# Differential attention by single heads, with the next head's projection between its matmuls

## The diff under test

The heads run one at a time, and four PSUM banks belong to projection, four to attention. The stream holds the q, k and v tiles head by head. While a head's attention runs, the next head's projection is issued in pieces of two to five steps (six passes each) between its matmuls; in the last head the pieces are the steps of the first output block. Value products are made once for the first 272 queries (three key tiles) and once for the last 256 (five key tiles), over probabilities that are zero where a query has no key; GpSimd clears their place at the start. The two softmax branches' score passes alternate. The scale -SC2 is put on q, so the softmax shift is a minimum that needs no negation; meta rows and the rest of a unit's probabilities are evicted in one piece. The norm's root is a power on GpSimd over five columns, spread by TensorE, in place of a root on ScalarE and a reciprocal on VectorE.

```diff
...
+        GEMM_BANK = 4 * (P_OUT2 % 2)
+        ATT_BANK = 4 - GEMM_BANK
+        S_BANK, T_BANK, O_BANK = ATT_BANK, ATT_BANK + 2, ATT_BANK + 3
+        HEADS = DIFF_HEADS
...
+        def p_home(part, u):
+            b = u % 5
+            if b == 0:
+                return a_pa(part, 0)[:, :, 0:META]
+            if b < 3:
+                return a_pa(part, 0, b + 1)[:, :, META + P * (b - 1):META + P * b]
+            return a_pb(part, 0, b + 1)[:, :, P * (b - 3):P * (b - 2)]
+        O_A, O_B = ps[:, O_BANK, P:P + QA], ps[:, O_BANK, P:3 * P]
...
+            for n in range(HEADS):
+                pool.wait_ge(s("d_e"), n + 1)
+                pool.tensor_tensor(cols[:, D_ROOT:D_ROOT + 5], cols[:, D_E:D_E + 5], root_w[:, :], ALU.pow).then_inc(s("d_root"), 1)
...
+            def d_bias(n):
+                slope = 2.0 ** (-8.0 * (n + 1) / DIFF_HEADS)
+                dve.tensor_scalar(ssum[:, :], dist[:, :], -slope, None, ALU.mult).then_inc(s("d_bias"), 1)
...
+            def d_min(u, c):
+                n, b = divmod(u, 5)
+                nq, nk, t = unit(u, c)
+                w = u % 3 * 2 + c
...
+                dve.wait_ge(s("d_bias"), n + 1)
+                dve.wait_ge(s("d_s"), 2 * u + c + 1)
+                if u >= 3 and c == 0:
+                    dve.wait_ge(s("d_tr"), u - 2)
+                dve.tensor_tensor_reduce(out=t, in0=scores(u, c), in1=ssum[0:nq, off:off + nk], scale=1.0, scalar=-NEG,
+                                         op0=ALU.add, op1=ALU.min, accum_out=cols[0:nq, D_MIN + w:D_MIN + w + 1]).then_inc(s("d_min"), 1)
...
+                once(dve, "d_rc", u + 1, dve.reciprocal(cols[0:nq, D_RC + w:D_RC + w + 2], cols[0:nq, D_SUM + w:D_SUM + w + 2]))
+                once(dve, "d_m1", u + 1, dve.tensor_scalar(t1, t1, r1, cols[0:nq, 84:85], ALU.mult, ALU.mult))
                 dve.scalar_tensor_tensor(t0, t0, r0, t1, op0=ALU.mult, op1=ALU.add).then_inc(s("d_a"), 1)
...
+                dve.wait_ge(s("d_hi"), u + 1)
+                dve.tensor_tensor(p_home(1, u), p_t(u), p_home(0, u).bitcast(f32), ALU.subtract).then_inc(s("d_lo"), 1)
+            def d_out(n, half):
+                dve.wait_ge(s("d_pv"), 2 * n + half + 1)
+                dst, src = (o_tmp(n)[:, 0:QA], O_A) if half == 0 else (o_tmp(n)[:, QA:T], O_B)
+                dve.tensor_copy(dst, src).then_inc(s("d_o"), 1)
...
+            def q_take(m):
+                dve.wait_ge(ps_full, 2 * P_QKV + 3 * m + 1)
+                dve.scalar_tensor_tensor(qkv_tmp(m, 0), q_tile(3 * m), -SC2, rr[:, 0, :], op0=ALU.mult, op1=ALU.mult).then_inc(ps_free, 1)
...
+            def o_mean(n):
+                dve.wait_ge(s("d_st"), n + 1)
+                dve.tensor_scalar(cols[:, D_E:D_E + 5], ps[:, O_BANK, 0:5], 1.0 / (P * (1 - LAM_INIT) ** 2), EPS / (1 - LAM_INIT) ** 2,
+                                  ALU.mult, ALU.add).then_inc(s("d_e"), 1)
...
+            def o_scale(n):
+                dve.wait_ge(s("d_spread"), n + 1)
+                for a, e, roots in [(0, QA, ps[:, S_BANK, 0:QA]), (QA, T, ps[:, S_BANK + 1, 0:T - QA])]:
+                    dve.scalar_tensor_tensor(o_tmp(n)[:, a:e], o_tmp(n)[:, a:e], smc("subln"), roots, op0=ALU.mult, op1=ALU.mult).then_inc(s("d_n"), 1)
...
+            for n in range(HEADS):
+                m, u = n + 1, 5 * n
+                d_min(u + 1, 0)
+                d_min(u + 1, 1)
+                if n:
+                    d_lo(u - 1)
+                d_mix(u)
+                if n:
+                    d_out(n - 1, 1)
+                v_lo2(n)
+                w_next(B_QKV + (3 * m + 1) // 2 if m % 2 else B_QKV + 3 * m // 2 + 1)
+                d_min(u + 2, 0)
+                d_min(u + 2, 1)
+                if n:
+                    o_mean(n - 1)
+                d_lo(u)
+                d_mix(u + 1)
+                if n:
+                    o_scale(n - 1)
+                if m < HEADS:
+                    q_take(m)
+                d_min(u + 3, 0)
+                d_min(u + 3, 1)
+                d_lo(u + 1)
+                d_mix(u + 2)
+                if n:
+                    o_low(n - 1)
+                if m < HEADS:
+                    qk_lo(m, 0)
+                    if m % 2:
+                        w_next(B_QKV + (3 * m + 3) // 2)
+                d_min(u + 4, 0)
+                d_lo(u + 2)
+                if m < HEADS:
+                    kv_take(m, 1)
+                d_min(u + 4, 1)
+                d_mix(u + 3)
+                d_out(n, 0)
+                if m < HEADS:
+                    qk_lo(m, 1)
+                    d_bias(m)
+                d_lo(u + 3)
+                if m < HEADS:
+                    d_min(u + 5, 0)
+                    d_min(u + 5, 1)
+                d_mix(u + 4)
+                if m < HEADS:
+                    kv_take(m, 2)
+            d_lo(5 * HEADS - 1)
+            d_out(HEADS - 1, 1)
+            o_mean(HEADS - 1)
+            o_scale(HEADS - 1)
+            o_low(HEADS - 1)
             out_tiles(B_OUT2, P_OUT2, NLATE)
...
+            def qkv(count):
+                nonlocal step
+                for _ in range(count):
+                    tau, k = divmod(step, KD)
+                    step += 1
...
+                    for a, e in cuts_of(T):
+                        dst = q_tile(tau)[:, a:e]
+                        zh, zl = z_part(0, k)[:, a:e], z_part(1, k)[:, a:e]
+                        pe.matmul(dst, wh, zh, start=(k == 0), stop=False)
+                        pe.matmul(dst, wh, zl, start=False, stop=False)
+                        last = pe.matmul(dst, wl, zh, start=False, stop=(k == KD - 1))
+                    if k == KD - 1:
+                        last.then_inc(ps_full, 1)
...
+            def out2_first(k):
+                b = B_OUT2
+                if k == 0:
+                    pe.wait_ge(wlo, b + 1)
+                    pe.wait_ge(ps_free, 2 * P_OUT2)
+                pe.wait_ge(s("d_olo"), k + 1)
+                for o in range(2):
+                    at = (o * KD + k) * P
+                    wh, wl = w_hi[:, b % 2, at:at + P], w_lo[:, b % 2, at:at + P]
+                    for a, e in cuts_of(NLATE):
+                        dst = banks(P_OUT2 % 2, o, NLATE)[:, a:e]
+                        zh, zl = late_part(0, k)[:, a:e], late_part(1, k)[:, a:e]
+                        pe.matmul(dst, wh, zh, start=(k == 0), stop=False)
+                        pe.matmul(dst, wh, zl, start=False, stop=False)
+                        last = pe.matmul(dst, wl, zh, start=False, stop=(k == KD - 1))
+                    if k == KD - 1:
+                        last.then_inc(ps_full, 1)
...
+            def d_pass(u, c, x, y, a, e, start, stop):
+                n, b = divmod(u, 5)
+                r = slice(64 * c, 64 * c + 64)
+                q0 = 0 if b == 0 else META + P * (b - 1)
+                dst = across(S_BANK, T)[:, a:e] if b == 4 else ps[:, S_BANK + c, a:e]
+                return pe.matmul(dst, a_qk(x, 0, n % 2)[r, q0:q0 + P], a_qk(y, 1, n % 2)[r, a:e], start=start, stop=stop)
             def d_s(u):
...
+                n, b = divmod(u, 5)
+                nk = unit(u, 0)[1]
+                e = max(nk, 2 * P) if b else nk
+                if b == 0:
+                    pe.wait_ge(s("dq_lo"), 2 * n + 2)
+                if b == 3 and n:
+                    pe.wait_ge(s("d_n"), 2 * n)
+                if u:
+                    pe.wait_ge(s("d_min"), 2 * u)
                 for c in range(2):
...
+                    d_pass(u, c, 0, 0, 0, e, True, False)
+                for c in range(2):
+                    d_pass(u, c, 0, 1, 0, e, False, False)
+                for c in range(2):
+                    d_pass(u, c, 1, 0, 0, e, False, True).then_inc(s("d_s"), 1)
...
+            def d_pv(n, half):
+                if half == 0:
+                    pe.wait_ge(s("dv_lo"), 2 * n + 2)
+                    pe.wait_ge(s("d_lo"), 5 * n + 3)
+                    pe.wait_ge(s("d_o"), 2 * n)
+                    for j in range(3):
+                        last = three(O_A, lambda x: a_dv(x, n % 2, j), lambda x: a_pa(x, j)[:, 0, :], j == 0, j == 2)
+                else:
+                    pe.wait_ge(s("d_lo"), 5 * n + 5)
+                    pe.wait_ge(s("d_o"), 2 * n + 1)
+                    for j in range(5):
+                        last = three(O_B, lambda x: a_dv(x, n % 2, j), lambda x: a_pb(x, j)[:, 0, :], j == 0, j == 4)
                 last.then_inc(s("d_pv"), 1)
...
-            gemm(B_QKV, T, z_ready=z_ready_for(pe, 3))
-            for g in range(GROUPS):
-                b0, p0 = B_QKV + 3 * g, P_QKV + 3 * g
-                if g:
...
-                    sub_stat(g - 1, 4 * ((p0 + 1) % 2))
-                    pe.wait_ge(s("d_root"), 2 * g)
-                gemm(b0 + 1, T, middle=None if g else stat_of(B_QKV, 4, T, 0))
-                gemm(b0 + 2, T)
...
-                d_s(first)
...
-                for u in range(first, first + UG):
-                    if u + 2 < first + UG:
```

(348 more changed lines are left out.)

112 lines of the change are left out of this document (16 added, 96 removed).

## The computation

```python
qkv = jnp.einsum('bld,de->ble', h, w_in)
...
for qs, qe in _query_blocks(L):          # 16 queries, then four blocks of 128
    s = jnp.einsum('bqhcd,bkhcd->bhcqk', q[:, qs:qe], k[:, :qe]).astype(jnp.float32) * scale
    dist = (pos[qs:qe, None] - pos[None, :qe]).astype(jnp.float32)
    bias = -slopes[:, None, None, None] * dist
    s = jnp.where(dist >= 0, s + bias, -jnp.inf)
    p = jax.nn.softmax(s, axis=-1)
    a = (p[:, :, 0] - lam * p[:, :, 1]).astype(v.dtype)
    outs.append(jnp.einsum('bhqk,bkhe->bqhe', a, v[:, :qe]))
o = jnp.concatenate(outs, axis=1)
o = _rmsnorm(o, subln_g) * (1.0 - lam_init)
return jnp.einsum('ble,ed->bld', o.reshape(bsz, L, N_HEADS * V_DIM), w_out)
```

## Where the time went without the edit

| | |
|---|---|
| median of three executions | 2194.26 us (2181.17 to 2195.03) |
| profiled execution | 2186.24 us, span 2184.4 us |
| mean granted TensorE clock | 0.938 |
| TensorE matmul busy | 2028.8 us, 93% |
| TensorE weight load busy | 1762.7 us, 81% |
| VectorE busy | 1100.2 us, 50% |
| ScalarE busy | 693.1 us, 32% |
| GpSimd busy | 160.5 us, 7% |

### Its profile

One profiled execution on the slowest core, in us unless ns is written; L12 is line 12 of the kernel. 1 busy time (PEld: TensorE's weight loads), 2 busy tenths in 40 slices (PEclk: granted clock), 3 DMA queues, 4 the chain that ended last, 5 costly groups with the idle time before them and its releaser, 6 DMA issues.

```text
span 2184.4 us, 27835 instructions
## 1 busy us (share of the span) xinstructions
PE 2028.8 (93%) x11528; PEld 1762.7 (81%) x11528; DVE 1100.2 (50%) x1648; ACT 693.1 (32%) x1009; POOL 160.5 (7%) x117
## 2 busy tenths in 40 slices
PE   7899788999999998888888899999989999999997
PEld 5677676888888777877867899999989977888885
DVE  7474646434434756567653633343365546343344
ACT  4443434222222334234332422232342234132231
POOL 3000013000000120000001300000120022000002
PEclk9996899999999997978968999999999999999998
DMA  4120102222222221101101122222212221222221
GB/s 164 59 96 20 49 20 78 89 104 78 99 94 104 87 80 39 59 20 40 39 20 59 59 97 93 93 85 96 96 58 97 94 93 65 97 97 96 96 89 45
DMA packets 25908, 166.08 MB, mean 76 GB/s; under 512 B 3792, under 2 KB 4048, under 8 KB 6352
## 3 DMA queue, kind: packets, MB, share of 16 engines
q1 hardware_dynamic: 25808, 164.66, 21.3%
HBM read 162.55 MB, written 2.10 MB: 75 GB/s over the span
## 4 chain that ended last, share of the span: by engine, by line
PE 82%; DVE 13%; ACT 3%; issue 1%; DMA 0%; SPq 0%; DVEq 0%
PE ps L296 24%; PE ps L297 24%; PE ps L298 24%; PE ps L1480 3%; DVE z_lo L403 2%; DVE w_lo L278 2%; PE ps L1482 2%; PE ps L1481 2%; DVE ps L452 2%; DVE h L465 1%; DVE sq L1338 1%; ACT w_hi L267 1%; DVE tmp L484 1%; PE ps L1707 1%; PE ps L336 1%
## 5 line engine op out<-in xcount | busy, mean ns | idle before, releaser
L296 PE MATMUL ps<-z_hi,w_hi 128*128 128x512 f32 (+2 forms) x2128 | 725.1, 341 | 63.1 <-DVE z_lo L403 38.7
L297 PE MATMUL ps<-z_lo,w_hi 128*128 128x512 f32 (+2 forms) x2128 | 718.2, 338 | 0.0
L298 PE MATMUL ps<-z_hi,w_lo 128*128 128x512 f32 (+2 forms) x2128 | 716.8, 337 | 0.0
L296 PEld LDWEIGHTS ps<-z_hi,w_hi 128*128 128x128 f32 x2128 | 407.5, 191 | 121.5 <-issue 36.7
L298 PEld LDWEIGHTS ps<-z_hi,w_lo 128*128 128x128 f32 x2128 | 406.9, 191 | 44.3
L297 PEld LDWEIGHTS ps<-z_lo,w_hi 128*128 128x128 f32 x2128 | 407.6, 192 | 42.5 <-issue 0.7
L278 DVE TENSOR_TENSOR w_lo<-w_raw,w_hi 128x2048 fp32r<-128x2048 f32 x152 | 348.1, 2290 | 158.3 <-ACT w_hi L267 158.3
L267 ACT ACTIVATE w_hi<-w_raw 128x2048 fp32r<-128x2048 f32 x152 | 289.8, 1907 | 430.6 <-PE ps L298 424.3
L296 PE MATMUL ps<-arena,w_hi 128*128 128x512 f32 (+2 forms) x1176 | 394.7, 336 | 14.0 <-DVE arena L1346 8.5
L297 PE MATMUL ps<-arena,w_hi 128*128 128x512 f32 (+2 forms) x1176 | 394.6, 336 | 0.0
L298 PE MATMUL ps<-arena,w_lo 128*128 128x512 f32 (+2 forms) x1176 | 393.8, 335 | 0.0
(11 more groups left out here) (244 smaller groups left out, 1645.2 us busy)
## 6 DMA issues: line engine op xcount, KB each, us to landing
w_raw<-wstream SPq DMA_DIRECT2D x152, 1024.0 KB, 4.8
h<-xT SPq DMA_DIRECT2D x8, 256.0 KB, 6.9
out<-h SPq DMA_DIRECT2D x8, 256.0 KB, 2.0
rope_cs<-pT SPq DMA_DIRECT2D x1, 512.0 KB, 5.7
acc<-pos SPq DMA_DIRECT2D x1, 256.0 KB, 2.8
acc<-lam SPq DMA_DIRECT2D x1, 128.0 KB, 8.6
sm<-small SPq DMA_DIRECT2D x1, 86.0 KB, 2.5
h<-metaT SPq DMA_DIRECT2D x1, 64.0 KB, 8.9
```

The costliest lines, as they stand in the source:

```text
L296: pe.matmul(dst, wh, zh, start=(k == 0), stop=False)
L297: pe.matmul(dst, wh, zl, start=False, stop=False)
L298: last = pe.matmul(dst, wl, zh, start=False, stop=(k == nk - 1))
```

## Forecast, written ahead of the run

PE and VectorE, both nearly full in lockstep, bound a head at 30 us. The stage's terms sum to 258 us, saving 367 + 11 - 258 = 120 us, less a few for handover: 2078 us, range 2045 to 2125.

## Timing with the edit

New time over old: 0.9737, so faster.

The changed kernel takes 2132.39 us (median of 4 executions, 2129.2 to 2134.28) against 2191.24 us before: a ratio of 0.9737, with a 95% interval of 0.97 to 0.9774. The gain is 59 us, half of the 116 that were forecast (2194.26 to 2078), and the time is 7 us above the range.

What follows compares the result with a forecast made beforehand.

Steps and rivals of the forecast that it cites:

- the interleaving itself: In the attention stage, two to four projection steps laid into every softmax wait should mostly keep PE at full clock.
- 27 us of reciprocals and some 25 us of small operations: VectorE work said to go from the stage, leaving about 180 us there, 23 a head.
- Half clock everywhere: Rival: short waits hold half clock, 213 us of PE work becomes some 425, kernel about 2262 us; chance 0.05.
- the sum of 258 us for the stage: First projection 18, seven heads 210, last head 22, closing norm 8; contains the first output block, 11 us.
- First projection, 18 us: Opening term of the stage: the first projection, ahead of the heads, claimed to take 18 us.
- Seven heads at 30 us: Heads with projection between their matmuls: PE and VectorE nearly full in lockstep, 30 us each, 210 in all.
- 27 us a head: PE's work in a head: projection 138 us and attention 75 us over eight heads, at 0.12 us a pass.
- the allowance of 3 us a head for lockstep: In each head, PE needs about 27 us, but 30 was taken since PE and VectorE run in lockstep.
- Last head and closing norm, 30 us: End of the stage: last head without projection to fill it 22 us, closing norm 8.

## Looking back

### Why the direction was right and the size wrong

**The main cause of the gain is the interleaving itself.** The next head's projection fills TensorE's waits for the softmax, and that also holds the clock up. With all work of the changed kernel kept, but the projection issued in two lumps a head, the kernel took 2189.48 us, as long as before (ratio 0.9992, 0.9979 to 1.0006). Two heads then cost 89.37 us instead of 71.78: 10.6 us more idle time and 7.0 us more busy time for the same matmuls, at a granted clock of 0.82 instead of 0.93. The prediction gave this reason, and it held.

**The work saved on VectorE was counted as gain, and in the lumped kernel it brought none.** The prediction took away 27 us of reciprocals and some 25 us of small operations. VectorE's busy time in the stage did fall, from 235.6 to 192.0 us. But the lumped kernel, with VectorE at 191.5 us, was no faster than before. In the changed kernel VectorE is busy 43 us of the 72 of two heads, and TensorE's waits are for single results that come late, not for a full VectorE. What the saved work would bring in the old order of the heads was not measured.

**The clock: right in direction.** Half clock everywhere was named as the way to be slower, and did not come: the half-clock time of the stage fell from 150 us (of 380) to 52 (of 319). But the forecast had none left, and ten stretches, 34 us in all, stand in six of the heads. Passes of 264 columns start every 0.12 us at the high level and every 0.22 at the low one. The Trainium skill (TensorE: Matmul & The Clock Gate, section "Back-to-back issue gap") gives the gap of isolated matmuls of N columns as about N / 2.4 + 2.5 ns warm (the high level) and N / 1.2 ns cold (the low one); an estimate from it for 264 columns is 113 and 220 ns. The trace agrees at the low level, and within 10 ns at the high one. Its section "Loop structure matters more than you think" says: "Whether your matmuls stay warm is determined by **your loop nest**". The same matmuls at 0.93 and at 0.82 of full clock agree with that.

**The step that failed is the sum of 258 us for the stage, which took 319.** Its three terms missed by 10, 38 and 13 us.

- *First projection, 18 us: it took 27.6.* The sum had 144 passes at 0.12 us and nothing else. TensorE waited 2.5 us in it for the low parts of the input and 1.8 for an eviction, and ran 6.83 us at half clock. In the kernel before, the first projection block had 3.41 us at half clock too, and the sum left that out.
- *Seven heads at 30 us: they took 35.5 each.* TensorE's work was put at 27 us a head. The norm's column sums and spreading matmuls, 2.9 us busy a head (12.7 + 10.1 us over eight), were not in that figure, nor was the half clock that follows the column sums. Without the norm factor a head took 33.3 us instead of 36.2, counted over the six heads from the first head's last value products, and the kernel 2107.77 us. The weight splits were counted as VectorE time only, not as something that stands ahead of a score's eviction in its queue. With splits of an eighth of their width a head took 33.7 us, and the kernel 2117.33. With both changes a head took 30.5 us and the kernel 2086.15: TensorE was then busy 28.3 us a head and idle 2.2, so the allowance of 3 us a head for lockstep was about right for all else, and these two terms are what it lacked. (That kernel also has less split work on VectorE and ScalarE than the forecast counted.)
- *Last head and closing norm, 30 us: they took 43.3.* Without the norm factor it was 35.3. There the norm is a chain with nothing beside it: square, column sums, mean, power on GpSimd, spreading, scaling, split; TensorE waits 1.50 us for the power and 2.4 for the last low part. The output block's 96 passes, 11 us, are too few to fill the last head: TensorE is idle for 11.3 of its 43.3 us.

What is left open: which half of a weight split, ScalarE's or VectorE's, costs more, and how much of the norm's 25 us is its matmuls and how much the clock behind them. No run parted these. The largest wait that is left, 10.5 us in all, was not tried at all: once in each head the value products of the second half wait for the last low part of the probabilities, mostly for 1.47 us. No piece of the projection lies between the last transposes and these products, and all three runs that were faster than the changed kernel still have this wait.

### What to carry to other kernels

Where an engine waits for short dependent steps, lay independent work between them in small pieces, here of two to five steps; the same work in two lumps a head gained nothing. In the sum, count every small matmul of the new schedule at the time of its weight load, and look in the other engines' queues for a long instruction (here 2.29 us) ahead of the one that frees a buffer. Fill the last round too, or count it by itself: here it took 43 us against 35.5 for a head with its filling.

### What the runs showed of the hardware

A matmul with one column is not cheap: the five column sums of a head, ten records, take 1.28 us, about as long as their ten weight loads, while they deliver five columns.

```profile
901.84 1.19 PEld L1916 LDWEIGHTS ps<-ones,sq 128*128 128x128 f32 x10
```

Behind such a run, and with no idle time of TensorE over 0.4 us in the 6 us ahead of it, the granted clock fell to half within 1 us in each of the heads 1 to 6 (head 0 has no sums). It isn't sure to: with the short weight splits it did so behind three of the six. Without column sums and spreading, only three half-clock stretches were left between the last value products of the first and the seventh head, each at the value products, behind an idle time of some 1.47 us; other heads had the same idle time and kept the clock. In two heads on end the clock was then 1.00. Five numbers in each partition raised to a power on GpSimd take 1.17 us, little beside a 528-wide reciprocal on VectorE (3.42 us), but in the last head TensorE waits for it.
